# Second block's middle stage: weights kept in fp32 without a split, convolution as one product and one sum per group of channels

### Which function is being tuned?

```python
def hybrid_mixer(xn, cos, sin, w_in, g_q_a, w_q_b, g_kv_a, w_kv_b,
                 conv_w, conv_b, conv_ln_g, conv_ln_b, w_o):
    proj = xn @ w_in
    q_a, kv_a, k_rope, conv_in = jnp.split(proj, [o1, o2, o3], axis=-1)
    q = (rms_norm_2(q_a, g_q_a) @ w_q_b).reshape(b, s, MLA_HEADS, QK_NOPE_DIM + QK_ROPE_DIM)
    kv = (rms_norm_2(kv_a, g_kv_a) @ w_kv_b).reshape(b, s, MLA_HEADS, QK_NOPE_DIM + V_HEAD_DIM)
    ...
    attn = causal_mla_attention(q_nope, q_rope, k_nope, k_rope, v)
    a, gate = jnp.split(conv_in, 2, axis=-1)
    c = a * jax.nn.sigmoid(gate)
    c = causal_depthwise_conv(c, conv_w, conv_b)
    c = jax.nn.silu(layer_norm(c, conv_ln_g, conv_ln_b))
    return jnp.concatenate([attn, c], axis=-1) @ w_o

h = h + rms_norm_2(mix, g_mix_post[i])
ffn = conv_gated_ffn(rms_norm_2(h, g_ffn_pre[i]), w_ffn_gate[i], w_ffn_up[i], ...)
h = h + rms_norm_2(ffn, g_ffn_post[i])
e = rms_norm_2(p[i] @ w_ple_proj[i], g_ple[i])
h = h + jax.nn.sigmoid(h @ w_ple_gate[i]) * e
```

### What does the change do?

The kv projection's 256 columns and the first block stay split in two. All other weights of the mixer stay in fp32: the copies to high and low parts are gone from ScalarE, VectorE and GpSimd, and each product is one fp32 matmul in place of three fp32r ones. The 32 columns of the rotary key get an own small chunk and a product in four row groups. The convolution becomes, for each of four channel groups, one multiplication over 34 x 31 overlapping windows, one sum over the last axis, and one addition of the bias, all on VectorE; its weights are first copied so that the taps of one channel stand in a row. The convolution ends ahead of the attention heads. The output projection runs head pair by head pair inside the attention loop, and the chunks have new places and an order of loads with other waits. The turns of the second gated half stand behind the first key product.

```diff
     w("w_in_2", (0, D), cols(384, 640))
-    w("w_in_2", (0, D), cols(1184, 1440))
-    w("w_in_2", (0, D), cols(576, 672))
-    for c in (672, 1440, 928, 0):
+    mid("w_in_2", (0, D), cols(640, 672))
+    for c in (1184, 672, 1440, 928, 0):
         mid("w_in_2", (0, D), cols(c, c + 256))
-    mid("w_in_2", (0, D), cols(256, 384))
     heads = np.arange(8)[:, None] * P
     mid("w_kv_b_2", (0, 256), np.concatenate([(heads + np.arange(HD)).ravel(), (heads + np.arange(HD, P)).ravel()]))
-    for c in (0, 384):
-        mid("w_q_b_2", (0, 384), cols(c, c + 384))
+    mid("w_in_2", (0, D), cols(256, 384))
+    mid("w_q_b_2", (0, 384), cols(0, 768))
     mid("w_ple_proj_2", (0, 256), cols(0, D))
-    for c in range(0, D, 256):
-        mid("w_o_2", (0, D), cols(c, c + 256))
+    for k in (0, 4, 2, 6):
+        mid("w_o_2", (k * P, (k + 2) * P), cols(0, D))
...
+        halves = [rawt[:, i // 2, 2048 * (i % 2):2048 * (i % 2) + 2048] for i in range(6)]
+        mid_at = {"kr": wkr, "gate0": A[:, 0:4 * T], "val0": A[:, 4 * T:8 * T], "gate1": A[:, 8 * T:12 * T], "val1": A[:, 12 * T:16 * T],
+                  "qa0": halves[1], "kvb": halves[5], "qa1": halves[2][:, 0:1024], "qb": rawt[:, 1, 1024:3328],
+                  "ple": A[:, 26 * T:30 * T], "mix01": halves[0], "mix45": halves[4], "mix23": halves[1], "mix67": halves[5]}
+        MID = list(mid_at)
...
-        MIDS = [("val0", None), ("gate1", None), ("val1", "gate0"), ("qa0", "kva1"), ("qa1", "gate1"), ("v23", "val1"),
-                ("qb0", "val0"), ("qb1", "kr"), ("e1", "kr"), ("mix0", "qa0"), ("mix1", "qa1"),
-                ("mix2", "qb1"), ("mix3", "v23")]
-        MID, MIDLANDS = [name for name, _ in MIDS], 5
...
-            mid_land(2, 6)
+            sp.wait_ge(s_pv, 8)
+            mid_land("kr", "gate0", "val0")
+            w_land(15)
+            mid_land("gate1", "val1")
+            w_land(16)
+            used(sp, 14)
+            mid_land("qa0", "kvb")
+            used(sp, 15)
+            mid_land("qa1", "qb", "ple")
+            full(sp, "kva1")
             tail_land(0)
-            mid_land(6, len(mids))
-            for i in (1, 2, 3, 4):
-                tail_land(i)
-
-            sp.wait_ge(s_pv2, 8)
-            sp.dma_start(gmixpost, a["g_mix_post_2"][0].partition_broadcast(C)).then_inc(s_gmix, 16)
-            for i in range(5, len(tails)):
+            tail_land(1)
+            mid_land("mix01", "mix45")
+            full(sp, "kr")
+            sp.wait_ge(s_wsel, 8)
+            tail_land(2)
+            full(sp, "qa1")
+            mid_land("mix23")
+            full(sp, "qb1")
+            tail_land(3)
+            sp.wait_ge(s_cv, CONV // P)
+            tail_land(4)
+            full(sp, "v23")
+            mid_land("mix67")
+            sp.wait_ge(s_qk2, 8)
+            tail_land(5)
+            full(sp, "mix1")
+            tail_land(6)
+            tail_land(7)
+            full(sp, "e")
+            for i in range(8, len(tails)):
                 tail_land(i)
...
-            g.wait_ge(s_cpad, 2)
-            for j in range(2):
-                for t in range(POOL_TAPS):
-                    src, wcol = cpad[:, j, t:t + NQ], col("conv_w_2", t * 4 + j)
-                    if t == 0:
-                        link(g.tensor_scalar(pacc[:, j, :], src, wcol, None, ALU.mult))
-                        continue
-                    link(g.tensor_scalar(ptmp, src, wcol, None, ALU.mult))
...
-            for m in MID_POOL:
-                if MID[m] == "mix0":
...
-                (rawm, lom), him = mid_places()[m]
-                words = mids[m][1] * mids[m][2]
-                g.wait_ge(s_midhi, m + 1)
-                g.tensor_tensor(lom[:, 0:words], rawm[:, 0:words], him[:, 0:words].bitcast(F32),
-                                ALU.subtract).then_inc(s_midlop, 1)
...
-            def mid_hi(n=1):
-
-                for _ in range(n):
-                    m = mh[0]
-                    act.wait_ge(s_midraw[m % MIDLANDS], 16 * (m // MIDLANDS + 1))
-                    mid_free(act, m)
-                    (rawm, _), him = mid_places()[m]
-                    words = mids[m][1] * mids[m][2]
-                    f(him[:, 0:words], rawm[:, 0:words], ACT.Copy).then_inc(s_midhi, 1)
-                    mh[0] += 1
...
+            f(convw, col("conv_w_2", 0, 4 * CW).rearrange("p (t j) -> p j t", j=4), ACT.Copy).then_inc(s_convw, 1)
...
-            def by_token(dst, stat, wts, ks, start, stop):
-
-                for n, k in enumerate(ks):
-                    (xh, xl), (wh, wl) = stat[k], wts[k]
-                    mm(dst, xh, wh, start=start and n == 0, stop=False)
-                    mm(dst, xh, wl, start=False, stop=False)
-                    ins = mm(dst, xl, wh, start=False, stop=stop and n == len(ks) - 1)
+            def by_token(dst, stat, wts):
+
+                count = wts.shape[1]
+                for k in range(count):
+                    ins = mm(dst, stat[:, k, :], wts[:, k, :], start=(k == 0), stop=(k == count - 1))
                 return ins
 
...
+            pe.wait_ge(s_wkr, 1)
+            turning = wkr.rearrange("p (k n) -> p k n", k=KD)
+            for k in range(KD):
+                ins = mm(ps[H * (k % 4):H * (k % 4) + H, 2, :], turning[:, k, :], R[:, k, :], start=k < 4, stop=k >= 4,
+                         skip_group_check=True)
+            fill("kr", ins)
...
+            window_product("gate0", GATEBANK[0])
+            window_product("val0", VALBANK[0])
...
+            window_product("gate1", GATEBANK[1])
+            turn_gated(0)
...
             nope_keys(0)
-            pe.wait_ge(s_kra, 1)
+            turn_gated(1)
             nope_keys(1)
...
+            def outputs(k):
+
+                name = "mix" + ("01", "23", "45", "67")[k // 2]
+                if name not in wo:
+                    wo[name] = mid_landed(pe, name)
+                if k >= 4:
+                    pe.wait_ge(s_silu, k - 3)
+                else:
+                    pe.wait_ge(s_mh2, k + 1)
+                for i in range(2):
+                    ins = mm(ps[0:C, MIXBANK + i, :], mixed2[:, k, :], wo[name][:, k % 2, 512 * i:512 * i + 512],
+                             start=k == 4, stop=k == 3)
+                    if k == 3:
+                        fill(f"mix{i}", ins)
...
+                if h in (2, 3, 4, 5):
+                    outputs(h + 2)
+                if h == 4:
+                    outputs(0)
+                elif h in (6, 7):
+                    outputs(h - 5)
...
-            taps = [(j, t) for t in range(POOL_TAPS, CW) for j in (0, 1)]
-            late = [(j, t) for t in range(CW) for j in (2, 3)]
-            taps += late[0:8] + [(0, None), (1, None)] + late[8:]
-
-            def conv(n):
-
-                for _ in range(min(n, len(taps) - cs[0])):
...
-                        src, wcol = cpad[:, j, t:t + NQ], col("conv_w_2", t * 4 + j)
-                        if tap_at[j] == 0:
-                            dve.wait_ge(s_cpad, 2 * (j // 2) + 2)
-                            dve.wait_ge(s_cpz, 1)
-                            ins = v.tensor_scalar(dst, src, wcol, col("conv_b_2", j), ALU.mult, ALU.add)
-                        else:
-                            ins = v.scalar_tensor_tensor(dst, src, wcol, dst, ALU.mult, ALU.add)
...
+            def conv(j):
+
+                dve.wait_ge(s_cpad, 2 * (j // 2) + 2)
+                dve.wait_ge(s_cpz, 1)
+                dve.wait_ge(s_convw, 1)
+                first = cpad[:, j, 0:1]
+                windows = bass.AP(first.tensor, first.offset, [first.ap[0], [1, NQ], [1, CW]])
+                link(v.tensor_tensor(taps, windows, convw[:, j, :].unsqueeze(1).broadcast_to([P, NQ, CW]), ALU.mult))
+                link(v.tensor_reduce(cacc[:, j, C0:C], taps, mybir.AxisListType.X, ALU.add))
+                v.tensor_scalar(cacc[:, j, C0:C], cacc[:, j, C0:C], col("conv_b_2", j), None, ALU.add).then_inc(s_cv, 1)
...
+            latents(0)
+            latents(1)
+            full(dve, "kr")
+            v.tensor_tensor(krin, ps[:, 2, :], rB, ALU.mult).then_inc(s_kra, 1)
+            dve.wait_ge(s_kra, 1)
+            dve.wait_ge(s_tab, 2)
+            v.tensor_tensor(tmpa, krin, cosT, ALU.mult).then_inc(s_kra, 1)
+            dve.wait_ge(s_ss, 2)
+            tok_variance(D, 0, 2)
+            tok_rstd(0).then_inc(s_rst, 1)
+            dve.wait_ge(s_cs, 17)
+            variance(ps[:, 4, 0:NT], 256)
             gated_value(0)
-            lo(1)
...
+            conv(0)
...
+            conv(1)
...
+            conv(2)
...
+            conv(3)
...
```

More of the change, by code:

```diff
@@ L540, in _, with mid_land @@
                     sp.dma_start(con[:, 0:C_TRI], a["con"][:, 0:C_TRI]).then_inc(s_con, 16)
[L542 to L549, removed]
+            def mid_land(*names):
+                for name in names:
+                    src, k, n = mids[MID.index(name)]
+                    sp.dma_start(mid_at[name][:, 0:k * n], src).then_inc(s_midraw[name], 16)
             def ada_land(i):
```

(144 more changed lines are left out.)

458 lines of the change are left out of this document (121 added, 337 removed).

### What does the profiler show before the change?

One profiled execution on the slowest core, in us unless ns is written; L12 is line 12 of the kernel. 1 busy time (PEld: TensorE's weight loads), 2 busy tenths in 40 slices (PEclk: granted clock), 3 DMA queues, 4 the chain that ended last, 5 costly groups with the idle time before them and its releaser, 6 DMA issues.

```text
span 523.9 us, 6936 instructions; the slowest of 8 cores (514.5 to 523.9 us)
## 1 busy us (share of the span) xinstructions
PE 463.8 (89%) x2567; PEld 322.3 (62%) x2567; DVE 361.5 (69%) x833; ACT 223.2 (43%) x395; POOL 123.9 (24%) x118
## 2 busy tenths in 40 slices
PE   0699989999999999698999899677966999999996
PEld 0356655668888886446787788555534965656433
DVE  1654896679989977998278878899797554434312
ACT  3132425444144234985246564447574533222202
POOL 0000000000002273089971008726363010000000
PEclk9989999998889999988999999978687799999999
DMA  8999750323313332000433123940957299999970
GB/s 238 339 336 275 245 191 1 102 80 103 99 42 96 149 111 87 2 1 1 161 125 116 31 96 129 304 188 28 320 245 269 83 275 286 362 332 338 344 284 20
DMA packets 12657, 89.49 MB, mean 171 GB/s; under 512 B 1632, under 2 KB 2544, under 8 KB 5328
## 3 DMA queue, kind: packets, MB, share of 16 engines
q1 hardware_dynamic: 11696, 86.14, 48.4%
q0 software_dynamic: 544, 1.61, 1.2%
q10 hardware_dynamic: 384, 1.31, 1.1%
HBM read 87.48 MB, written 0.26 MB: 167 GB/s over the span
## 4 chain that ended last, share of the span: by engine, by line
PE 66%; DVE 22%; ACT 5%; DMA 4%; issue 2%; SPq 0%; DVEq 0%
PE ps L1760 11%; PE ps L1181 9%; PE ps L1182 8%; PE ps L1183 8%; DVE A L2248 5%; DMA raw<-in_stream_dram 2%; PE ps L1767 2%; PE ps L1244 2%; PE ps L1351 2%; DMA R<-in_xT_dram 2%; PE ps L1524 2%; DVE A L2352 2%; PE ps L1525 2%; PE ps L1526 2%; DVE A L1876 1%
## 5 line engine op out<-in xcount | busy, mean ns | idle before, releaser
L1181 PE MATMUL ps<-Bh,whi 128*128 128x512 f32 (+1 forms) x176 | 73.7, 419 | 1.5 <-DVE R L2185 1.5
L1182 PE MATMUL ps<-Bl,whi 128*128 128x512 f32 (+1 forms) x176 | 70.4, 400 | 0.0
L1183 PE MATMUL ps<-Bh,wlo 128*128 128x512 f32 (+1 forms) x176 | 70.1, 399 | 0.0
L763 ACT ACTIVATE whi<-raw 128x2048 fp32r<-128x2048 f32 (+3 forms) x19 | 34.0, 1790 | 39.2 <-DMA raw<-in_stream_dram 39.2
L640 POOL COPY A<-A 128x1 f32<-128x1 f32 x4 | 2.7, 666 | 176.4 <-ACT A L885 165.3
L1181 PEld LDWEIGHTS ps<-Bh,whi 128*128 128x128 f32 (+1 forms) x176 | 34.0, 193 | 15.9 <-issue 7.3
L1850 DVE TENSOR_TENSOR wlo<-raw,whi 128x2048 fp32r<-128x2048 f32 (+3 forms) x18 | 38.2, 2124 | 2.6 <-ACT whi L763 2.6
L2248 DVE SCALAR_TENSOR_TENSOR A<-A,vec 128x66 f32<-128x66 f32 x108 | 38.9, 425 | 0.0
L1183 PEld LDWEIGHTS ps<-Bh,wlo 128*128 128x128 f32 (+1 forms) x176 | 33.9, 193 | 7.7
L1182 PEld LDWEIGHTS ps<-Bl,whi 128*128 128x128 f32 (+1 forms) x176 | 34.0, 193 | 7.5 <-issue 0.7
L1181 PE MATMUL ps<-Ar,whi 128*128 128x512 f32 x72 | 30.1, 417 | 7.2 <-DVE Ar L2292 5.2
(11 more groups left out here) (385 smaller groups left out, 1072.4 us busy)
## 6 DMA issues: line engine op xcount, KB each, us to landing
raw<-in_stream_dram SPq DMA_DIRECT2D x21, 1024.0 KB, 5.1
A<-in_stream_dram SPq DMA_DIRECT2D x6, 2048.0 KB, 27.3
A<-in_stream_dram SPq DMA_DIRECT2D x10, 1024.0 KB, 14.6
rawt<-in_stream_dram SPq DMA_DIRECT2D x5, 2048.0 KB, 21.9
Rf<-in_stream_dram SPq DMA_DIRECT2D x3, 2048.0 KB, 23.4
A<-in_gate_dram SPq DMA_DIRECT2D x4, 1024.0 KB, 8.2
Bhf<-in_stream_dram SPq DMA_DIRECT2D x2, 2048.0 KB, 22.9
Blf<-in_stream_dram SPq DMA_DIRECT2D x2, 2048.0 KB, 19.7
```

The costliest lines, as they stand in the source:

```text
L763: f(whi[:, w % HIS, 0:k * nn], raw[:, (w + 2) % RAWS, 0:k * nn], ACT.Copy).then_inc(s_hi, 1)
L1181: mm(dst, wh, xh, start=start, stop=False)
L1182: mm(dst, wh, xl, start=False, stop=False)
L1183: return mm(dst, wl, xh, start=False, stop=stop)
```

### How fast was the old version?

| | before |
|---|---|
| time, median of 3 runs (lowest, highest) | 530.19 us (529.14, 534.5) |
| profiled execution: its own time | 525.68 us |
| profiled execution: span of the slowest core | 523.9 us |
| busy: TensorE (PE) / VectorE (DVE) | 463.8 us (89%) / 361.5 us (69%) |
| busy: ScalarE (ACT) / GpSimd (POOL) | 223.2 us (43%) / 123.9 us (24%) |
| DMA | 89.49 MB, mean 171 GB/s |
| chain that ended last, by engine | PE 66%, DVE 22%, ACT 5%, DMA 4% |

### What was predicted before the run?

Ahead of the feed-forward part VectorE was busy 60.4 of 71 us and TensorE wasn't the bound. Savings of 30, 9 and 8 us, less 8 for TensorE, made 39; 15 were given back, leaving 24: 506 us, between 495 and 518.

### Faster or slower?

Faster: a run takes 3.7% less time than it did.

The changed kernel took 511.61 us (median of 4 runs, 510.02 to 512.42) against 529.66 us (median of 4: the three executions of the table before and one of 528.25): a ratio of 0.963, 95% interval 0.955 to 0.971. It is 18.0 us faster; 24 were forecast.

What follows compares the result with a forecast made beforehand.

Steps and rivals of the forecast that it cites:

- The largest term of the sum: Convolution on VectorE: 108 taps of 38.9 us give way to eight passes of 1054 elements, 9 us; VectorE sheds 30 us.
- the 15 us given back at the end: Attention part: taken off the 39 us saving, as it then waits on TensorE and on norms.
- The scaling: Scaling of probabilities on VectorE: from 1608 ns to about 0.5 us a head without GpSimd beside it, 9 us less.
- The waits behind split chunks: Waits behind weight chunks that must be split after landing go: an estimated 8 us less.
- TensorE's price: 512 columns cost 0.90 us in fp32 against 0.69 in three fp32r passes; over some 58 products, 8 us more net.
- The attention part on TensorE: Attention part waits on TensorE, which has about 4 us for each head with the output projection inside.
- The feed-forward part: After the attention part: starts 24 us earlier and keeps its length, as it ran at clock 1.00.
- the forecast's slower case: fp32 products run at clock 0.73 and tail chunks feed the feed-forward part late: 538 us; slower by over 1% had 0.03.

### Why was the prediction right, and 6 us short?

The kernel was forecast at 506 us, 495 to 518, and took 511.61: the direction and the range held, the size was 6 us short. That it came so close is in part luck. The largest term of the sum, 30 us for the convolution's taps, was right that VectorE had too much to do and wrong about why, and the 15 us given back at the end came from no row.

**The main cause.** The time fell because GpSimd's nine subtractions, which made the low parts of the mixer's weights, are gone. VectorE stood behind them: the scaling of a head's probabilities took 3.94 us beside a subtraction and 0.48 without. In the kernel before, with each subtraction replaced by one memset and nothing else changed, the time went from 525.1 to 501.6 us. With three memsets in a row, so that the low part came later than in the kernel before, it was still 506.8 us. So about 18 of those 23.5 us were VectorE standing behind a GpSimd instruction that reads SBUF, and at most 5 the delay of the low part. The whole change brought 18.0 us.

**The taps.** The forecast took 30 us off VectorE because 108 taps of 38.9 us gave way to eight passes of 9 us. That step missed its size and its reason. The passes cover 66 columns, not 34, and took 18.2 us, so 20.7 us went. The old taps were dear for another reason than their number: with the memsets the same 108 took 23.7 us, and with single taps put back into the changed kernel it took 507.96 us against 526.9 before on that chip, the same ratio as the change. With the passes cut to 33 columns the undisturbed cores took 502.0 us (median span) in place of 505.0, so the wrong count of elements accounts for about 3 of the 6 us; overlapping intervals leave that likely only.

**The scaling.** It was forecast at about 0.5 us a head without GpSimd beside it, and took 0.482. That term had the main cause right and its 9 us came, but it saw the blocking in one instruction only, while it sat in the taps and the rotary key as well, some 29 us of instruction time in all.

**The waits behind split chunks.** The sum took 8 us for chunks that must be split after they land; no row gave that price. The three memsets, which make the low part later than one does, cost 5.2 us more than one, and that is the most that a later low part can be worth here. What the wait for the high part was worth was not tried.

**TensorE's price.** Forecast: 0.90 us for 512 columns in fp32 against 0.69 in three fp32r passes. In the trace after, 16 products of 256 columns took 7.07 us, so 0.88 for 512. TensorE was busy 469.6 us against 463.8, so 5.8 more where 8 were forecast. From about 340 us to the end of the attention loop the granted clock was 0.87 to 0.94 where it had been 0.73 to 0.82, which offsets part of it.

**The attention part on TensorE.** Forecast: about 4 us a head with the output projection inside. From the third head to the eighth, from one turning of the probabilities (L1550) to the next, the chain shows 3.7 to 3.9 us and once 5.6 us, when two of the projection's steps fell on one head: 20.8 us for five heads. The start was slower: from 366.51 to 372.86 us the chain runs over ScalarE, which loads a function table twice there and once more right after, as the SiLU of the convolution now stands between two heads. In the kernel before, the SiLU came at 412.41 us, with loads at 410.06 and 414.62, beside TensorE's output projection. In these steps L978 is the exponentials of a head, L983 the SiLU, L1550 a head's turning, L1543 its scores, L1560 its values and L1577 the output projection. The chain that ended last, after:

```profile
366.51 0.28 ACT A L964
366.81 1.28 ACT L978
368.11 1.52 ACT A L978 x4
369.64 1.28 ACT L983
370.94 1.54 ACT A L983 x4
372.48 0.38 ACT A L970
373.00 1.51 PE ps L1560 x8
...
381.75 0.33 PE ps L1550 x4
382.09 0.86 PE ps L1543 x2
382.95 0.81 PE ps L1560 x8
383.75 1.89 PE ps L1577 x4
385.64 0.33 PE ps L1550 x4
```

The sum had no term for these loads of 1.28 us each. What they cost was not tried.

Along the chains of the two slowest cores, the scores of the first heads began 5.4 us earlier (363.39 against 368.81), the loop took 41 us in place of 42 although 14 of the projection's 16 products now lie in it, and from its end to the feed-forward part it took 8.3 us in place of 18.5. That makes the 16.6 us by which the feed-forward part began earlier; 24 were forecast.

**The feed-forward part.** It was said to keep its length, and did not. On the slowest core it took 95.0 us (412.60 to 507.62) against 91.7 (429.19 to 520.9). From its first product to the end of the span it took 96.7 to 98.1 us on the eight cores, where it had taken 94.7 to 94.9. In the kernel before with one memset in place of each subtraction it began at 395.8 to 406.7 us, earlier than in the changed kernel (404.2 to 412.5), and took 94.7 to 94.8 us on seven of the eight cores, so starting early is not the reason. The chain shows where, in the kernel after (L1627 is a feed-forward product):

```profile
423.04 4.36 PE ps L1627 x32
...
429.39 3.60 PE ps L1627 x32
...
473.40 20.94 PE ps L1627 x88
```

The last step took 19.06 us before, at a granted clock of 1.00; here it was 0.92 from 470 to 494 us. What lowered it is open. As 328 GB/s at share 1.00 fed it without a wait of TensorE for a chunk, late chunks, which the forecast's slower case feared, did not matter.

**Where the rest went.** The kernel with one memset in place of each subtraction is faster than the changed one (0.955 of before against 0.963). Some 2.5 us of that are the longer feed-forward part. For the rest, dearer fp32 products, table loads inside the loop and a loop with hardly a gap on TensorE stand against what the other parts save; their shares were argued from the traces and not separated. With the 3 us of the convolution's columns, the feed-forward part makes up most of the 6 us of the miss, though the other terms had errors both ways.

### What carries over to other kernels?

Where a VectorE group's mean is far above its median (here 425 against 276 ns), part of its busy time may be waiting: look at GpSimd's timeline beside it before you replace the instruction. Work that looks free on an idle GpSimd, such as a 2048-column subtraction of 4.5 us, can cost a full VectorE nearly its whole length; 16 subtractions of 512 columns beside a VectorE with slack cost nothing that could be seen (514.48 against 513.93 us). And count a new instruction's elements from its constants, not from memory: 66 columns read as 34 were likely half of this miss.

### What did the runs show of the hardware?

- GpSimd's memset of 2048 columns takes 1.81 us and the subtraction 4.5 us. Beside the memset, taps that read two operands from SBUF stayed at 286 ns, while scalings went from 482 to 732 ns. The Trainium skill (SBUF — State Buffer, "Who interferes with whom") says that two SBUF inputs contend only with a GpSimd instruction that reads SBUF, and a two-port mode with any; both agree.
- Moving 16 products out of a loop where TensorE had hardly a gap changed nothing (504.4 against 505.0 us): there the place of the work did not matter.
- TensorE's clock was lower where it was stalled: it was granted 0.73 in the attention part with the subtractions, 0.87 from 362 to 385 us with three memsets in place of each, and 1.00 there with one. That the stall caused it is argued from the rows, as TensorE waited for scalings of 3.94 us between heads, and not shown.
